# First feed-forward product with token rows, split in two around the norm, and new ring places

### Which function is being tuned?

```python
def rmsnorm(x, gain):
    xf = x.astype(jnp.float32)
    y = xf * lax.rsqrt(jnp.mean(xf * xf, axis=-1, keepdims=True) + NORM_EPS)
    return (y * gain.astype(jnp.float32)).astype(x.dtype)

def swiglu(h, w_gu, w_down):
    gate, up = jnp.split(h @ w_gu, 2, axis=-1)
    return (jax.nn.silu(gate) * up) @ w_down
...
    for l in range(DEPTH):
        x = x + 0.5 * swiglu(rmsnorm(x, ffn1_norm[l]), ffn1_w_gu[l], ffn1_w_down[l])
        x = x + hybrid_mixer(rmsnorm(x, mix_norm[l]), cos, sin, w_in[l], ...)
        x = x + 0.5 * swiglu(rmsnorm(x, ffn2_norm[l]), ffn2_w_gu[l], ffn2_w_down[l])
    return rmsnorm(x, final_norm)
```

### What was edited?

Ahead of a feed-forward step, the first piece is computed with tokens as rows: the activations are stationary and 256 weight columns move. The product for the first token tile (`g0h`, `g0l`) stands inside the boundary, that for the second in `gate_up`. Activation and product of gate and up are then done on token rows, and the result is turned back by two transposes (`gt`) after the second piece. The 7 spare products go, the 11 stay. In the boundary, the high split of the second piece and both low parts of the first token tile stand earlier. Ring places of the second block are searched with one or two shifts in the feed-forward pieces, and must leave places 0 and 1 as the first two to come free; those of the first block are chosen with the haste rounded. The final norm's gain of the first block is loaded ahead of the next layer's first piece instead of its third. At the start of the kernel, the first weight split stands after the norm of the first token tile, and 16 spare products (`warm`) are added. Bookkeeping lines (bank lists, counts of signals, tables of parts) are left out here, and the removed `first_product` too.

```diff
                 ("rs", m, 1), ("xt", m, 1, 0), ("xt", m, 1, 1), ("rn", m, 1), half_steps[1],
                 ("xm", m, 1, 0), ("xm", m, 1, 1), ("nl", m, 1, 0), ("nl", m, 1, 1)]
     else:
-        out += [("xt", m, 1, 0), q(3, 1)] + xe(3) + [("sq", m, 3), ("nl", m, 0, 0), ("rs", m, 1),
-                ("xt", m, 1, 1), ("nl", m, 0, 1), ("kb", m, 0), ("rn", m, 1), ("kb", m, 1), ("xm", m, 1, 0), ("xm", m, 1, 1), ("sh", second),
-                ("nl", m, 1, 0), ("nl", m, 1, 1), ("sl", second)]
+        out += [("xt", m, 1, 0), q(3, 1)] + xe(3) + [("sq", m, 3), ("nl", m, 0, 0), ("nl", m, 0, 1),
+                ("sh", second), ("g0h", first[1]), ("rs", m, 1), ("xt", m, 1, 1), ("g0l", first[1]), ("rn", m, 1), ("kb", first[1]), ("xm", m, 1, 0), ("xm", m, 1, 1), ("nl", m, 1, 0), ("nl", m, 1, 1), ("sl", second)]
     return out + [("xu", i) for i in range(4) if scaled]
-BOUNDARY = {"sh", "sl", "wl", "dl", "sq", "xt", "rs", "rn", "kb", "xm", "nl", "dh"}
+BOUNDARY = {"sh", "sl", "wl", "dl", "sq", "xt", "rs", "rn", "kb", "xm", "nl", "dh", "g0h", "g0l"}
...
     for j in range(FT):
         out.append(("gu", f, j))
+        if j == 1:
+            out.append(("gt", f))
         if j >= 1:
             out.append(("hs", f, j - 1))
         if j >= 5 and j % 2:
...
         return ["dense"]
     if k == "gu":
-        return [2 * (step[2] % 2), 2 * (step[2] % 2) + 1]
+        return [2 * (step[2] % 2), 2 * (step[2] % 2) + 1] if step[2] else [0]
+    if k == "gt":
+        return [4]
     if k == "u":
...
-        def placed(pieces, n, shift, since):
-
-
+        def placed(pieces, n, later, shift=1):
             to, last, haste = {}, [i - n for i in range(n)], 0.0
             for m, p in enumerate(pieces):
-                k = sorted(range(n), key=last.__getitem__)[shift if since <= m < since + n - shift else 0]
+                k = sorted(range(n), key=last.__getitem__)[shift if m in later else 0]
                 if last[k] >= first[p]:
                     return None
                 haste += 1.0 / (first[p] - last[k])
                 to[p], last[k] = k, at[self.last[p]]
-            return last != sorted(last), haste, to
+            return last != sorted(last), haste, to, sorted(range(n), key=last.__getitem__)
         def places(pieces, n):
-            ways = [placed(pieces, n, shift, since) for shift in range(n) for since in range(n, len(pieces))
-                    if first[pieces[since]] not in mixer]
-            return min((w for w in ways if w), key=lambda w: w[:2])[2]
+            if blk and n == RING:
+                free = [m for m, p in enumerate(pieces) if p[0] == "gu" and 4 <= p[2] <= 16]
+                single = [range(m, m + k) for m in free for k in (1, 3)]
+                ways = [placed(pieces, n, {*a, *b}) for a, b in itertools.combinations(single, 2)
+                        if max(a) + 4 <= min(b)] + [placed(pieces, n, {*a}) for a in single]
+                return min((w for w in ways if w), key=lambda w: (w[3][:2] != [0, 1], w[1]))[2]
+            ways = [placed(pieces, n, range(since, since + n - shift), shift) for shift in range(n)
+                    for since in range(n, len(pieces)) if first[pieces[since]] not in mixer]
+            ways = ways if blk else ways[::-1]
+            return min((w for w in ways if w), key=lambda w: (w[0], w[1] if blk else round(w[1], 1)))[2]
         self.slot = places(self.pieces, RING)
         self.high = places(self.split, HIGHS)
...
 FIRST = [("sq", 0, 0), ("sq", 0, 1), ("xt", 0, 0, 0), ("xt", 0, 0, 1), ("rs", 0, 0), ("sq", 0, 2), ("xt", 0, 1, 0),
-         ("sq", 0, 3), ("rs", 0, 1), ("xt", 0, 1, 1), ("rn", 0, 0), ("sh", ("in", 0)), ("xm", 0, 0, 0), ("xm", 0, 0, 1),
-         ("nl", 0, 0, 0), ("nl", 0, 0, 1), ("rn", 0, 1), ("sl", ("in", 0)), ("dh", 0), ("sh", ("in", 1)),
-         ("xm", 0, 1, 0), ("xm", 0, 1, 1), ("sl", ("in", 1)), ("nl", 0, 1, 0), ("nl", 0, 1, 1), ("dh", 1)]
+         ("sq", 0, 3), ("rs", 0, 1), ("xt", 0, 1, 1), ("rn", 0, 0), ("xm", 0, 0, 0), ("xm", 0, 0, 1),
+         ("nl", 0, 0, 0), ("nl", 0, 0, 1), ("rn", 0, 1), ("warm",), ("sh", ("in", 0)), ("xm", 0, 1, 0), ("xm", 0, 1, 1),
+         ("sl", ("in", 0)), ("dh", 0), ("sh", ("in", 1)), ("nl", 0, 1, 0), ("nl", 0, 1, 1), ("sl", ("in", 1)), ("dh", 1)]
 SETUP_AFTER = {("d", 1): 0, ("d", 3): 1, ("d", 4): 2, ("d", 5): 3, ("d", 6): 4}
...
                 for n, piece in enumerate(PLANS[L[0]].pieces[:RING]):
-                    if n == 2 and L == (1, 0):
+                    if n == 0 and L == (1, 0):
                         load_gain(before)
                     if n == 2 and before is None:
                         load_tables()
...
-            def keep_busy(L, m, i):
-                first = ("gu", m // 2, 0)
-                if i == 0:
-                    arrived(L, first)
-                    claim(L, first)
-                w = weights_split(L, first, KD, 256)[0]
-                for _ in range((7, 11)[i]):
-                    pe.matmul(bank_of(L, first)[:, 0:256], w[:, 0, 0:P], w[:, 1], start=True, stop=True)
+            def first_high(L, m, t, acc, w):
+                for h in range(2):
+                    pe.wait_ge(*x_high(L, 4 * m + 2 * t + h + 1))
+                    for k in range(4 * h, 4 * h + 4):
+                        for part in range(2):
+                            pe.matmul(acc, h_high[:, k, t * P:(t + 1) * P], w[part][:, k, :],
+                                      start=(k == part == 0), stop=False)
+            def first_low(L, m, t, acc, w):
+                for h in range(2):
+                    pe.wait_ge(*x_low(L, 4 * m + 2 * t + h + 1))
+                    for k in range(4 * h, 4 * h + 4):
+                        mm = pe.matmul(acc, h_low[:, k, t * P:(t + 1) * P], w[0][:, k, :], start=False,
+                                       stop=(k == KD - 1))
+                return mm
+            def g0_high(L, f):
+                arrived(L, ("gu", f, 0))
+                first_high(L, 2 * f, 0, claim(L, ("gu", f, 0), 0)[:, 0:256], weights_split(L, ("gu", f, 0), KD, 256))
+            def g0_low(L, f):
+                first_low(L, 2 * f, 0, bank_of(L, ("gu", f, 0), 0)[:, 0:256], weights_split(L, ("gu", f, 0), KD, 256))
+            def keep_busy(L, f):
+                acc = claim(L, ("gt", f))
+                w = weights_split(L, ("gu", f, 0), KD, 256)[0]
+                for _ in range(11):
+                    pe.matmul(acc[:, 0:256], w[:, 0, 0:P], w[:, 1], start=True, stop=True)
+            def g0_turned(L, f):
+                acc = claim(L, ("gt", f))
+                pe.wait_ge(*drained(L, ("gu", f, 0), 0))
+                for t in range(TT):
+                    mm = turn(acc[:, t * P:(t + 1) * P], ffn_gate[:, 0, t * P:(t + 1) * P])
+                mm.then_inc(fills(L, ("gt", f)), 1)
+            def warm_up(L):
+                acc = bank_of(L, ("d", 0))
+                for _ in range(16):
+                    pe.matmul(acc[:, 0:P], ident, ident, start=True, stop=True)
...
                 arrived(L, piece)
                 w = weights_split(L, piece, KD, 256)
-                for s in range(2):
-                    acc = claim(L, piece, s)
-                    part = slice(s * P, (s + 1) * P)
-                    product = first_product if j == s == 0 else split_product
-                    at = (L, 2 * f) if j == s == 0 else ()
-                    product(acc, lambda k: both(w, k, part), *at).then_inc(fills(L, piece, s), 1)
+                if j == 0:
+                    acc = bank_of(L, piece, 0)[:, 256:512]
+                    first_high(L, 2 * f, 1, acc, w)
+                    first_low(L, 2 * f, 1, acc, w).then_inc(fills(L, piece, 0), 1)
+                else:
+                    for s in range(2):
+                        acc = claim(L, piece, s)
+                        split_product(acc, lambda k: both(w, k, slice(s * P, (s + 1) * P))).then_inc(fills(L, piece, s), 1)
             def down_quarter(L, f, dd, i, kks):
...
             def gate_up(L, f, j):
-                act.wait_ge(*drained(L, ("gu", f, j), 0))
+                src = ffn_gate[:, j % 4]
+                to = ffn_tanh[:, j % 4]
+                if j == 0:
+                    act.wait_ge(*filled(L, ("gu", f, 0), 0))
+                    src = v(bank_of(L, ("gu", f, 0), 0)[:, :], t=TT, n=256)[:, :, 0:P]
+                    to = v(to, t=TT, n=P)
+                else:
+                    act.wait_ge(*drained(L, ("gu", f, j), 0))
                 if j >= 4:
-                    act.wait_ge(*hid_done(L, f * FT + j - 3))
-                act.activation(ffn_tanh[:, j % 4], ffn_gate[:, j % 4], ACT.Tanh, scale=0.5)\
-                   .then_inc(ffn_tanh_done.sem, 1)
+                    act.wait_ge(*hid_done(L, f * (FT - 1) + j - 3))
+                act.activation(to, src, ACT.Tanh, scale=0.5).then_inc(ffn_tanh_done.sem, 1)
             def small_values(L):
...
             def gate_up(L, f, j):
                 step = ("gu", f, j)
+                if j == 0:
```

(33 more changed lines are left out.)

### Where does the old version spend its time?

The page is one execution under the profiler, slowest core; times in us unless marked ns, Lnnn a source line. Parts: engine busy times, 40 slices in busy tenths (PEclk is TensorE's granted clock), DMA queues, the critical chain, the costliest instruction groups (busy, mean ns, idle before and its releaser), DMA issues.

```text
span 2062.3 us, 36493 instructions
## 1 busy us (share of the span) xinstructions
PE 2004.9 (97%) x15589; PEld 1812.7 (88%) x15589; DVE 1326.4 (64%) x1734; ACT 906.9 (44%) x1282; POOL 191.1 (9%) x218
## 2 busy tenths in 40 slices
PE   6999999999989999899999999999999999999998
PEld 6999989999978889799988888888897999888887
DVE  4675684674877778754536877777777545357775
ACT  4544444444444446553423444444455543324443
POOL 0200013000100001400101000000014011110000
PEclk9999999999999999999999999999999999999999
DMA  6455455455556655333324666566553333235663
GB/s 221 144 167 177 165 168 172 156 163 164 174 157 191 184 184 169 103 115 112 103 83 138 186 187 186 169 195 186 186 177 113 104 123 101 85 123 164 190 197 133
DMA packets 347737, 320.41 MB, mean 155 GB/s; under 512 B 9932, under 2 KB 317753, under 8 KB 347577
## 3 DMA queue, kind: packets, MB, share of 16 engines
q1 hardware_dynamic: 345800, 317.60, 48.7%
q10 hardware_dynamic: 1776, 0.48, 0.1%
HBM read 317.01 MB, written 1.05 MB: 154 GB/s over the span
## 4 chain that ended last, share of the span: by engine, by line
PE 93%; DVE 2%; ACT 2%; issue 1%; DMA 1%; POOL 1%; SPq 0%; DVEq 0%; POOLq 0%; ACTq 0%
PE banks L1132 18%; PE banks L1133 17%; PE banks L1134 17%; PE banks L1196 16%; PE banks L1195 7%; PE banks L1127 6%; PE banks L1605 3%; PE banks L1153 3%; ACT ring_high L1743 1%; DVE ring_low L2061 1%; PE banks L1198 1%; PE banks L1336 1%; PE banks L1323 1%; DMA ring<-in_w_in 1%; PE banks L1332 0%
## 5 line engine op out<-in xcount | busy, mean ns | idle before, releaser
L2061 DVE TENSOR_TENSOR ring_low<-ring,ring_high 128x2048 fp32r<-128x2048 f32 x284 | 659.1, 2322 | 356.0 <-ACT ring_high L1743 354.3
L1743 ACT ACTIVATE ring_high<-ring 128x2048 fp32r<-128x2048 f32 x284 | 542.3, 1911 | 223.5 <-PE banks L1134 176.7
L1196 PE MATMUL banks<-hT_low,ring_high 128*128 128x512 f32 x1376 | 475.0, 396 | 0.0
L1132 PE MATMUL banks<-hT_low,ring_high 128*128 128x256 f32 x1408 | 409.2, 291 | 0.0
L1134 PE MATMUL banks<-hT_low,ring_low 128*128 128x256 f32 x1408 | 398.1, 283 | 0.0
L1133 PE MATMUL banks<-hT_low,ring_high 128*128 128x256 f32 x1344 | 380.5, 283 | 0.0
L1195 PE MATMUL banks<-hT_low,ring_low 128*128 128x256 f32 x1204 | 335.8, 279 | 0.0
L1196 PEld LDWEIGHTS banks<-hT_low,ring_high 128*128 128x128 f32 x1376 | 248.3, 188 | 47.9
L1132 PEld LDWEIGHTS banks<-hT_low,ring_high 128*128 128x128 f32 x1408 | 270.0, 192 | 5.2 <-issue 2.6
L1134 PEld LDWEIGHTS banks<-hT_low,ring_low 128*128 128x128 f32 x1408 | 269.8, 192 | 0.0
L1133 PEld LDWEIGHTS banks<-hT_low,ring_high 128*128 128x128 f32 x1344 | 258.1, 192 | 0.6 <-issue 0.5
(11 more groups left out here) (211 smaller groups left out, 2587.2 us busy)
## 6 DMA issues: line engine op xcount, KB each, us to landing
ring<-in_w_in SPq DMA_DIRECT2D x122, 1024.0 KB, 5.0
ring<-in_ffn_w_gu SPq DMA_DIRECT2D x176, 512.0 KB, 4.7
ring<-in_ffn_w_down SPq DMA_DIRECT2D x44, 1024.0 KB, 5.0
ring<-in_w_out SPq DMA_DIRECT2D x16, 1024.0 KB, 4.9
ring<-in_w_branch SPq DMA_DIRECT2D x12, 1024.0 KB, 5.0
ring<-in_w_br_mla SPq DMA_DIRECT2D x4, 1024.0 KB, 5.1
ring<-in_w_br_fox SPq DMA_DIRECT2D x4, 1024.0 KB, 5.1
ring<-in_w_br_dn SPq DMA_DIRECT2D x4, 1024.0 KB, 5.1
```

The lines of the kernel that those rows point to most:

```text
L1132: pe.matmul(acc, lhs[0], rhs[0], start=start, stop=False)
L1196: mm = pe.matmul(acc[:, :], lhs(k)[0], h_pair[:, :, k], start=(k == 0), stop=(k == KD - 1))
L1743: return act.activation(o, i, ACT.Copy)
L2061: return dve.tensor_tensor(o, i0, i1, op)
```

### How long did it take before?

| what | value |
|---|---|
| median of 3 runs | 2065.68 us (2064.43 to 2068.47) |
| profiled execution, its own time | 2064.05 us |
| profiled execution, span | 2062.3 us |
| PE busy | 2004.9 us (97%) |
| DVE busy | 1326.4 us (64%) |
| ACT busy | 906.9 us (44%) |
| DMA, mean | 155 GB/s |
| chain that ended last | PE 93%, DVE 2%, ACT 2%, issue 1%, DMA 1%, POOL 1% |

### What was predicted before the run?

TensorE, 97% busy, was taken to bound the kernel. Gains of 1.7 + 2 + 5 = 8.7 us, lowered to 7.7 for the ring's places, gave 2058.0 us, between 2052.5 and 2065.0.

### What happened to the run time?

New time over old: 0.9912, so faster.

The changed kernel takes 2046.80 us (median of 4 runs, 2045.55 to 2048.98), beside 2065.05 us for the kernel before on the same chip: a ratio of 0.9912, 95% interval 0.9896 to 0.9927, so 18.3 us faster. 7.7 us had been forecast. The profiled execution took 2048.0 us, with a span of 2046.2 us.

What follows compares the result with a forecast made beforehand.

Steps and rivals of the forecast that it cites:

- the start: Kernel start: rounding copies and low parts of the first token tile done ahead of the first weight split free 1.7 us.
- the gain that lands late: Boundary into the second block: loading the gain first removes about 2 us of TensorE's 2.81 us wait, once.
- the feed-forward's first product: Ahead of four feed-forward steps: one 2.95 us half of the narrow products moves before the norm's end; 1.3 us each, 5 in all.
- new places: Weight loads: changed places in the ring may give some time back, lowering the predicted gain from 8.7 to 7.7 us.
- The debits: Feed-forward boundaries: norm delayed about 0.8 us, TensorE held about 0.5 by the second piece's low split, transposes about 0.3.
- The rival: Four boundaries: ScalarE's copy waits for the second piece, new places start loads later; 3 us lost each, 2070 us; slower 0.10.

### Why was the prediction wrong?

The direction was right, the size was not: 7.7 us were forecast and 18.3 us came, outside the range. The sum had three terms (the start 1.7 us, the gain that lands late 2 us, the feed-forward's first product 5 us), less 1 us for new places.

**The main cause is a part that was not costed: the order of the first block's weight splits.** The prediction took the search for places only as something that "may give some back". Yet the new choice, which left the first block's ring places as they were, gave its high parts other places, and that moved four weight splits in each of its two layers. One of them had stood, with another, on VectorE directly ahead of a softmax whose result TensorE turns next: the two took 4.49 us and TensorE waited 2.25 us; with one split (2.29 us) the wait is 0.28 us. Behind the long wait the kernel before also ran 3.4 us at half clock, some 1.5 us more. In the traces the two layers gain 3.8 us each. With only this choice put back the changed kernel took 2053.39 us, 6.6 us more than 2046.80 and inside the range that was stated; with only this choice and the early gain put into the kernel before, 10.8 us of its time went. The step that failed: the diff changes one search that serves two sets of places, and the prediction looked at the ring and not at the high parts, nor at the order that follows from them.

**The early gain: right mechanism, half the size.** About 2 us were counted for a wait of 2.81 us in the boundary into the second block. The wait fell to 0.66 us, and with it went a stretch of 3.4 us at half clock, which the prediction had left out; the boundary gained 4.0 us in the trace. With the gain loaded late again the kernel took 2050.95 us, 4.2 us more (intervals overlap); in its trace the boundary took 4.1 us more, and a wait of 2.86 us and 3.4 us at clock 0.50 were back.

**The feed-forward's first product: right by the traces.** The prediction moved half of the narrow products ahead of the norm's end; 1.3 us for each step, 5 in all, were forecast; the four steps gained 1.6, 1.5, 1.4 and 1.4 us, 5.9 in all. The debits were there too: in the boundary that was read, TensorE's product with the norm's root came 0.6 us later and the first product behind the norm 0.5 us later (0.8 forecast), and the second piece waited 0.39 us for its low part (0.5 forecast). No run did this part alone, or parted it from the second block's new ring places.

**The start: right in mechanism, its size a matter of the clock.** 1.7 us were counted for the first weight split, with the spare products to "fit into the wait". The first weight product did start 1.5 us earlier (20.26 against 21.77 us), but in the changed kernel's trace only 0.2 us were left at the 121st weight product. TensorE idled 3.01 us between the 16 spare products and the first weight product, and ran at half clock to 26.1 us, where the kernel before had the full clock from 24.7 us. That was no fixed loss: in the traces of three other kernels with the same start the 121st product came 1.2, 1.3 and 1.5 us earlier than before, with 3.4 us at half clock. What the prediction left out is that TensorE's clock decides how much of the earlier start stays. With 28 spare products the trace shows no half clock there and 2.1 us gained, but the measured time did not move (ratio 0.9910 against 0.9912).

**The rival did not come.** It had ScalarE reach its earlier copy of the second piece before that piece had landed, and hold the norm's copies behind it. In the trace that copy starts without a wait for DMA in all four boundaries, at 1854.78 us in the one that was read.

**What the mixers did was not foreseen.** They lost 3.1 and gained 1.6 us in the traces, with the low-clock stretches at other places. The kernel before with only the choice of high places and the early gain put in, whose mixers keep their program, shows them where the changed kernel has them, so they go with the earlier arrival. Why a stretch falls where it does was not tried.

By the trace: start 0.2, first block 7.5, gain 4.0, feed-forwards 5.9, mixers -1.5 us, together the 16.1 us by which the span is shorter. The medians differ by 18.3 us: the profiled execution after (2048.0 us) lies 1.2 us above its median, the one before (2064.05 us) 1.0 us below.

### What carries over to other kernels?

A search that chooses places also writes the program's order: print the order of every engine before and after, and cost each piece of work that crosses a step on which the bottleneck waits, even in stages that the change does not name. On an engine that runs in order, two pieces of slack work back to back ahead of a short chain (here 4.49 us ahead of a softmax, and a wait of 2.25 us) can cost a wait that one alone hardly does (0.28 us). Where TensorE bounds the kernel, price a wait by its length plus what the granted clock shows behind it, and ask of spare products whether they reach up to the work without overrunning it: 16 that ended 3.0 us ahead of it left the low clock, 8 in a wait delayed the work by 0.85 us.

### What was not expected of the hardware?

TensorE's clock fell to the lower level behind waits of 2.25 us (0.50 for 3.4 us, products 0.21 instead of 0.12 us apart), and not every time: with the same wait of 2.25 us in both layers of one execution (the changed kernel with the old order put back), the granted clock stayed at 1.00 in the first and was 0.52 in the second. With the wait filled by spare products it stayed at 1.00 in both, in one execution. A low-clock stretch also does not always cost time: one of 3.4 us in the kernel before slowed TensorE by 1.5 us, and its next waits were shorter by as much. The Trainium skill, "TensorE: Matmul & The Clock Gate", section "What's actually happening", says that the same kernel may run a different number of products at the low clock from one execution to the next; the starts here agree, with 6.8 us at clock 0.50 in the changed kernel and 3.4 us in three kernels with the same start.
